# A trunk layer on eight cores: weights as the stationary fp32 operand instead of the moving, split one

**Profile.** The page is one execution under the profiler, slowest core; times in us unless marked ns, Lnnn a source line. Parts: engine busy times, 40 slices in busy tenths (PEclk is TensorE's granted clock), DMA queues, the critical chain, the costliest instruction groups (busy, mean ns, idle before and its releaser), DMA issues.

```text
span 254.0 us, 3043 instructions; the slowest of 8 cores (249.4 to 254.0 us)
## 1 busy us (share of the span) xinstructions
PE 224.9 (89%) x986; PEld 132.8 (52%) x986; DVE 215.6 (85%) x252; ACT 183.1 (72%) x226; POOL 34.4 (14%) x29
## 2 busy tenths in 40 slices
PE   1599999857999996899999989999999999999990
PEld 1376554424766642546664645566664545547750
DVE  0688958899999798889999999999877879888894
ACT  1779768855858691699665798887685676686793
POOL 5105000081340398000000000000000000000001
PEclk9999999999999999999999999999999999999998
DMA  6999999999999999999999999999999999999801
GB/s 140 305 315 344 325 324 350 314 294 344 321 341 299 343 326 299 324 341 339 335 341 332 296 317 335 348 341 329 344 301 312 324 349 340 337 344 316 274 26 46
DMA packets 22231, 77.96 MB, mean 307 GB/s; under 512 B 2796, under 2 KB 2796, under 8 KB 22216
## 3 DMA queue, kind: packets, MB, share of 16 engines
q1 hardware_dynamic: 21684, 77.23, 93.3%
q0 software_dynamic: 304, 0.36, 0.4%
q10 hardware_dynamic: 228, 0.18, 0.3%
HBM read 77.42 MB, written 0.34 MB: 306 GB/s over the span
## 4 chain that ended last, share of the span: by engine, by line
DMA 44%; DVE 22%; PE 18%; ACT 10%; issue 4%; SPq 2%; ACTq 0%
DMA w_raw<-in_slabs_dram 44%; DVE w_lo L649 19%; ACT w_hi L507 6%; PE z L322 5%; PE z L317 4%; PE z L318 4%; PE acc L322 2%; PE acc L318 2%; PE acc L317 2%; SPq L289 1%; ACT L533 1%; ACT L529 1%; ACT silu L529 0%; ACT x_tok L568 0%; SPq L281 0%
## 5 line engine op out<-in xcount | busy, mean ns | idle before, releaser
L649 DVE TENSOR_TENSOR w_lo<-w_raw,w_hi 128x1024 fp32r<-128x1024 f32 (+1 forms) x156 | 185.3, 1221 | 25.6 <-ACT w_hi L507 24.4
L507 ACT CAST w_hi<-w_raw 128x1024 fp32r<-128x1024 f32 (+1 forms) x156 | 150.7, 994 | 43.0 <-DMA w_raw<-in_slabs_dram 39.3
L317 PE MATMUL z<-w_hi,xg_hi 128*72 128x512 f32 (+2 forms) x112 | 46.5, 415 | 5.3 <-ACT w_hi L507 5.2
L322 PE MATMUL z<-w_lo,xg_hi 128*72 128x512 f32 (+2 forms) x112 | 37.8, 413 | 8.5 <-DVE w_lo L649 8.1
L318 PE MATMUL z<-w_hi,xg_lo 128*72 128x512 f32 (+2 forms) x112 | 45.2, 403 | 0.0
L317 PE MATMUL z<-w_hi,a_hi 128*72 128x512 f32 (+1 forms) x112 | 42.2, 381 | 0.4 <-ACT w_hi L507 0.4
L318 PE MATMUL z<-w_hi,a_lo 128*72 128x512 f32 (+1 forms) x112 | 41.7, 377 | 0.0
L322 PE MATMUL z<-w_lo,a_hi 128*72 128x512 f32 (+1 forms) x112 | 33.5, 386 | 2.0 <-DVE w_lo L649 1.4
L322 PEld LDWEIGHTS z<-w_lo,xg_hi 128*72 128x72 f32 (+2 forms) x112 | 15.9, 154 | 23.4 <-DVE w_lo L649 17.3
L317 PEld LDWEIGHTS z<-w_hi,xg_hi 128*72 128x72 f32 (+2 forms) x112 | 17.4, 156 | 17.4 <-ACT w_hi L507 8.7
L322 PEld LDWEIGHTS z<-w_lo,a_hi 128*72 128x72 f32 x112 | 14.1, 141 | 15.2 <-DVE w_lo L649 9.8
(11 more groups left out here) (119 smaller groups left out, 174.1 us busy)
## 6 DMA issues: line engine op xcount, KB each, us to landing
w_raw<-in_slabs_dram SPq DMA_DIRECT2D x144, 512.0 KB, 15.8
w_raw<-in_slabs_dram SPq DMA_DIRECT2D x4, 256.0 KB, 15.5
xt<-in_x_t_dram SPq DMA_DIRECT2D x2, 256.0 KB, 5.5
ws<-in_ws_t_dram POOLq DMA_DIRECT2D x1, 288.0 KB, 8.9
out_y_dram<-u SPq DMA_DIRECT2D x1, 144.0 KB
out_y_dram<-u ACTq DMA_DIRECT2D x1, 144.0 KB
col<-in_cols_dram ACTq DMA_DIRECT2D x1, 36.0 KB, 4.2
out_v_dram<-v POOLq DMA_DIRECT2D x1, 32.0 KB, 6.7
```

Of the source, the lines that this page charges most:

```text
L317: pe.matmul(out, hi[:, k], w_hi[:, n % RING, c], start=k == first_k, stop=False)
L322: done = pe.matmul(out, hi[:, k], w_lo[:, n % RING, c], start=False, stop=k == last_k)
L507: act.copy(w_hi[:, s % RING, at], w_raw[:, s % RAW, at]).then_inc(hi_ready, 1)
L649: dve.tensor_tensor(w_lo[:, s % RING, at], w_raw[:, s % RAW, at], fbits(w_hi[:, s % RING, at]), ALU.subtract).then_inc(lo_ready, 1)
```

**Starting point.**

| what | before |
|---|---|
| timed, median of 3 (range) | 259.38 us (257.71 to 260.18) |
| profiled execution, span of the slowest core | 254.0 us |
| all cores | 249.4 to 254.0 us |
| busy: PE, PEld, DVE, ACT | 224.9, 132.8, 215.6, 183.1 us |
| chain that ended last: DMA, DVE, PE, ACT | 44%, 22%, 18%, 10% |
| moved | 77.96 MB, mean 307 GB/s |

**Computes.**

```
xn = rmsnorm(x, norm_mix)
u, v, B, C, h, gA, gB = split(xn @ w_in)            # 1024 x 7168
u, v = gelu(u), layernorm(gelu(v))
a = u * (tril(w_s[g]) @ v + b_s[g])                 # 8 groups of 128 columns
bconv = B * causal_conv3(concat(state, C * h))
m = sigmoid(gA) * (a @ w_pa) + sigmoid(gB) * (bconv @ w_pb)
x = x + m @ w_o                                     # three of 1024 x 1024
x = x + (silu(xn2 @ w_gate) * (xn2 @ w_up)) @ w_down    # xn2 = rmsnorm(x, norm_ffn); 1024 x 2816
y = rmsnorm(x, norm_final)
```

**Patch.** The rounding, the subtracting, the transposes and the hi and lo operands are gone; all products are plain fp32. A 128x128 tile of a weight is the stationary operand, the 72 own tokens (76 for C and h, which need the conv's earlier rows) pass, and the result has features on partitions, as the next product needs it. Only v keeps tokens as stationary operand and 512 weight columns moving. The sums of squares of the three norms are products with a matrix of ones, and the norm's factor is multiplied into xn and x2n before the products, not after them. The raw ring has 15 slots, freed by TensorE itself. The products with w_down all follow the whole FFN hidden layer.

```diff
-W = 512
-KS = 4
-SLAB = KS * W
+KF = D_FF // P
...
-RAW = 6
-RING = 4
+RAW = 15
...
-        w_raw = sb("w_raw", [P, RAW, SLAB])
-        w_hi = sb("w_hi", [P, RING, SLAB], F32R)
-        w_lo = sb("w_lo", [P, RING, SLAB], F32R)
+        w = sb("w", [P, RAW, SLAB])
...
         @block.sync
-                        sp.wait_ge(lo_ready, pieces_to(before - 1) + (i + 1) * pieces(before) // 2)
+                    sp.wait_ge(unit_used, n - RAW + 1)
...
         @block.tensor
+            def tiles(name, moving):
+
+                rows, out = rows_of(name), psum(name)
...
+                for j in range(tiles_of(name)):
+                    n, first = FIRST_UNIT[name] + j // 2, j % 2 * KD * P
+                    for k in range(KD):
+                        at = first + k * P
+                        piece_there(n, at)
+                        if name in ("C0", "gate0") and j == 0 and k % KS == 0:
+                            pe.wait_ge(x_ready if name == "C0" else x2_ready, k // KS + 1)
+                        last = pe.matmul(out[:, j, :], w[:, n % RAW, at:at + P], moving[:, k, 0:rows],
+                                         start=k == 0, stop=k == KD - 1)
+                    if j % 2:
+                        last.then_inc(unit_used, 1)
...
+            def v_block(name):
...
+                    last = pe.matmul(z[:, bank(name), :], xn[:, k, :], w[:, n % RAW, at:at + W],
+                                     start=k == 0, stop=k == KD - 1)
...
-                    last = pe.matmul(out, ws[:, g, :], v[:, g * P:(g + 1) * P], start=True, stop=True)
+                    last = pe.matmul(out, v[:, g * P:(g + 1) * P], ws[:, g, :], start=True, stop=True)
...
+            def sum_squares(out, src, ks, first, final):
+
+                for k in ks:
+                    last = pe.matmul(out, ones[:], src[:, k, :], start=k == first, stop=k == final)
+                return last
+
+            def down(name):
...
+                for k in range(KF):
+                    n, at = FIRST_UNIT[name] + k // (KF // 2), k % (KF // 2) * P
+                    piece_there(n, at)
+                    last = pe.matmul(out, w[:, n % RAW, at:at + P], hid[:, k, :], start=k == 0, stop=k == KF - 1)
...
+            for name in ("C0", "h0", "C1", "h1"):
+                tiles(name, xn)
+            for name in ("v0", "v1"):
+                v_block(name)
+            for name in ("u0", "u1", "B0", "B1"):
+                tiles(name, xn)
+            mixing()
+            for name in ("gA0", "gA1", "gB0", "gB1"):
+                tiles(name, xn)
...
+            pe.wait_ge(m_made, 2)
+            tiles("wo0", m)
+            tiles("wo1", m)
...
+            for n in range(2):
+                pe.wait_ge(sq2_made, n + 1)
+                last = sum_squares(sum_2, squares, range(n * KS, (n + 1) * KS), 0, KD - 1)
+            last.then_inc(stat_done, 1)
+            for b in range(len(FF_TILES)):
+                tiles(f"gate{b}", x2n)
+                tiles(f"up{b}", x2n)
+            pe.wait_ge(h_made, len(FF_TILES))
+            for n in range(KD):
+                down(f"down{n}")
```

More of the change, by code:

```diff
@@ L76 @@
[L76 to L91, removed]
@@ L143 @@
-NORM_MIX, NORM_FFN, CONV_W, STATE = 0, KD, 2 * KD, 2 * KD + TAPS * KD
+SLAB = 2048
+KS = 4
+W = 512
+HALF_F = KF // 2 * P
+IN_AT = {name: n * D for n, name in enumerate(("u", "v", "B", "C", "h", "gA", "gB"))}
+BLOCKS = ["C0", "h0", "C1", "h1", "v0", "v1", "u0", "u1", "B0", "B1", "gA0", "gA1", "gB0", "gB1",
+          "pa0", "pb0", "pa1", "pb1", "wo0", "wo1"]
+FF_TILES = [4, 4, 4, 4, 4, 2]
+FF_LAST = len(FF_TILES) - 1
+for _b in range(len(FF_TILES)):
+    BLOCKS += [f"gate{_b}", f"up{_b}"]
+BLOCKS += [f"down{_n}" for _n in range(KD)]
@@ new lines, with kind_of, number_of, tiles_of @@
+MATRIX = {"pa": "w_pa", "pb": "w_pb", "wo": "w_o", "gate": "w_gate", "up": "w_up"}
+def kind_of(name):
+    return name.rstrip("0123456789")
+def number_of(name):
+    return int(name[len(kind_of(name)):])
+def tiles_of(name):
+    return FF_TILES[number_of(name)] if kind_of(name) in ("gate", "up") else 4
+def units_of(name):
+    return 2 if kind_of(name) in ("v", "down") else tiles_of(name) // 2
+FIRST_UNIT, UNITS = {}, 0
+for _name in BLOCKS:
+    FIRST_UNIT[_name] = UNITS
+    UNITS += units_of(_name)
@@ new lines, with block_end, edges, loads_to @@
+FIRST_DOWN = FIRST_UNIT["down0"]
+def block_end(name):
+    return FIRST_UNIT[name] + units_of(name)
+WHOLE = (0, SLAB)
+HALVES = (0, SLAB // 2, SLAB)
+def edges(n):
+    if n < FIRST_DOWN:
+        return HALVES if n < 2 else WHOLE
+    if n == UNITS - 1:
+        return (0, 5 * P, 8 * P, HALF_F)
+    return (0, HALF_F)
+def pieces(n):
+    return len(edges(n)) - 1
+RAW = 15
+MAX_PIECES = 3
+def loads_to(n, i):
+    return sum(pieces(m) > i for m in range(n % RAW, n + 1, RAW))
+Z_BANKS = 5
+NORM_MIX, NORM_FFN, NORM_FINAL = 0, KD, 2 * KD
@@ L166, in trunk_kernel @@
         lnb = sb("lnb", [P, D])
[L167 to L170, removed]
+        col = sb("col", [P, COLS])
+        gain = sb("gain", [P, NORMS])
+        ws = sb("ws", [P, GROUPS, OWN])
+        bs = sb("bs", [P, GROUPS, OWN])
+        u = sb("u", [P, KD, OWN])
+        c_sb = sb("c_sb", [P, KD, CONV])
         xc = sb("xc", [P, KD, CONV])
+        halo = sb("halo", [P, KD, 2 * HALO])
+        left = sb("left", [P, KD, 2 * HALO])
@@ L183, in trunk_kernel @@
-        ident = sb("ident", [P, P])
+        gates = sb("gates", [P, 2, KD, OWN])
+        a = sb("a", [P, KD, OWN])
+        m = sb("m", [P, KD, OWN])
+        m_b = sb("m_b", [P, KS, OWN])
+        x2 = sb("x2", [P, KD, OWN])
+        x2n = sb("x2n", [P, KD, OWN])
+        silu = sb("silu", [P, 2, KS, OWN])
+        hid = sb("hid", [P, KF, OWN])
+        y = sb("y", [P, KD, OWN])
+        ones = sb("ones", [P, P])
+        ms = sb("ms", [P, P])
+        root = sb("root", [P, P])
+        inv = sb("inv", [P, P])
@@ L210, in trunk_kernel @@
-        turn_ps = ctx.enter_context(nc.psum_tensor("turn_ps", [P, 2, W], F32))
+        var_eps = sb("var_eps", [P, 1])
+        v_root = sb("v_root", [P, 1])
+        v_inv = sb("v_inv", [P, 1])
+        v_step = sb("v_step", [P, 1])
+        v_fac = sb("v_fac", [P, 1])
+        v_rstd = sb("v_rstd", [P, 1])
+        eps = sb("eps", [P, 1])
+        spare = sb("spare", [P, 1])
+        ga, gb = gates[:, 0], gates[:, 1]
+        lng_row = hid[0:1].rearrange("p k n -> p (k n)")[:, 0:D]
+        lnb_row = gates[0:1].rearrange("p s k n -> p (s k n)")[:, 0:D]
@@ L212, in sem @@
+        bs_line = silu[0:1].rearrange("p s k n -> p (s k n)")
+        z = ctx.enter_context(nc.psum_tensor("z", [P, Z_BANKS, W], F32))
+        stat = ctx.enter_context(nc.psum_tensor("stat", [P, W], F32))
+        mix = ctx.enter_context(nc.psum_tensor("mix", [P, 2, W], F32))
+        sum_x, sum_2, sum_3 = stat[:, 0:P], stat[:, P:P + OWN], stat[:, 2 * P:2 * P + OWN]
         def sem(name):
             return ctx.enter_context(nc.semaphore(name))
-        raw_loaded = [[sem(f"raw_loaded{n}_{i}") for i in range(2)] for n in range(RAW)]
@@ L216, in trunk_kernel @@
-        last_loaded = [sem(f"last_loaded{i}") for i in range(2)]
+        loaded = [[sem(f"loaded{n}_{i}") for i in range(MAX_PIECES)] for n in range(RAW)]
+        unit_used = sem("unit_used")
         xt_loaded = [sem(f"xt_loaded{i}") for i in range(2)]
[L218 to L221, removed]
+        cols_loaded, ws_loaded, bs_loaded = sem("cols_loaded"), sem("ws_loaded"), sem("bs_loaded")
@@ L247, in bank @@
         def bank(name):
-            return BLOCKS.index(name) % 4
-        def turn_bank(t, rows=OWN, blocks=KS):
-            n = TURNS.index(t) % 2
-            return turn_ps[:, n, 0:blocks * rows].rearrange("p (k n) -> p k n", k=blocks)
-        def blocks_of(t):
-            return FFN_WIDTH[int(t[1:])] // P if t[0] == "h" else KS
-        def pair(t):
-            n, k = int(t[-1]), KS
-            if t[0] == "h":
-                k = blocks_of(t)
-                return h_hi[:, n % 2, 0:k, :], h_lo[:, n % 2, 0:k, :]
-            hi, lo = {"a": (a_hi, a_lo), "B": (b_hi, b_lo), "m": (m_hi, m_lo)}[t[0]]
-            return hi[:, n * KS:(n + 1) * KS, :], lo[:, n * KS:(n + 1) * KS, :]
@@ L266, in fbits, with rows_of, psum, four @@
-        def fbits(ap):
-            return ap.bitcast(F32)
+            return BLOCKS.index(name) % Z_BANKS
+        def rows_of(name):
+            return CONV if kind_of(name) in ("C", "h") else OWN
+        def psum(name, tiles=None):
+            n, k = rows_of(name), tiles or tiles_of(name)
+            return z[:, bank(name), 0:k * n].rearrange("p (k n) -> p k n", k=k)
         def half(n):
             return slice(n * W, (n + 1) * W)
+        def four(n):
+            return slice(n * KS, (n + 1) * KS)
@@ L272, in trunk_kernel, with spread_cols, spread_tokens @@
+        def spread_cols(first, k, n):
+            return gain[:, first:first + k].rearrange("p (k n) -> p k n", n=1).to_broadcast((P, k, n))
+        def spread_tokens(k, n):
```

(325 more changed lines are left out.)

513 lines of the change are left out of this document (64 added, 449 removed).

**Outcome.** The edit cost 70.9% of the run time.

The changed kernel takes 442.01 us (median of 4 runs, 441.74 to 442.18) against 258.62 us before: 1.709 times as long (95% interval 1.704 to 1.714). The forecast was 287 us, at most 303.

What follows compares the result with a forecast made beforehand. TensorE was to bound with a stream of 252 to 263 us; with 12, 2, 7 and 6 us around it the span was 279 to 290 us, timed runs having lain 5 us above it before. Forecast 287 us, range 271 to 303.

Steps and rivals of the forecast that it cites:

- two microseconds for a slow clock at the start: Around TensorE's stream, at the kernel's start: a slow clock was to cost 2 us.
- 7 us for the merge and the second norm: Between TensorE's products: 7 us for the merge and the second norm, in which TensorE has nothing else.
- The pace of a pass: In TensorE's weight products: two passes per fp32 tile, the load setting the pace, 0.107 to 0.112 us each.
- The direction: Whole kernel: slower by over 1%, chance 0.83, as TensorE's 252 to 263 us exceed what the weight transfers need.
- The rest of the sum: Whole kernel: TensorE's stream and the estimates around it gave a span of 279 to 290 us; timed runs 5 above before.
- The passes with weight tiles: On TensorE: 1,088 weight tiles of 128x128, two passes each, were to take 233 to 244 us.
- the first products: At the kernel's head: 12 us until the first norm is done.
- the timed runs: Whole kernel: timed runs lay 5 us above the span in the kernel before.
- The v blocks: On TensorE: 32 passes of 512 moving columns at 0.43 us each add 14 us.
- The other side: Weight loads on TensorE at 0.06 us a pass, the stream bounds, kernel 246 us; faster by over 1%: 0.13.
- Its 155 us for TensorE: In the case of a faster kernel: TensorE needs about 155 us if loads go at 0.06 us a pass.

**Why the prediction was wrong.**

- **The step that failed: two microseconds for a slow clock at the start.** The forecast of 287 us counted 2 us for a slow clock at the start and nothing after it; so it took TensorE to have its full clock from then on. In the kernel before that was so: its products of 512 columns started 0.43 us apart at first, and 0.23 us apart from 17 us on.

```profile
16.22 0.63 PE L318 MATMUL z<-w_hi,xg_lo 128*128 128x512 f32 x1
16.65 0.62 PE L322 MATMUL z<-w_lo,xg_hi 128*128 128x512 f32 x1
...
17.34 0.39 PE L318 MATMUL z<-w_hi,xg_lo 128*128 128x512 f32 x1
17.57 0.39 PE L322 MATMUL z<-w_lo,xg_hi 128*128 128x512 f32 x1
```

  In the changed kernel the clock was low for 54 us at the start and from 173 us to the end. This is the main cause of the outcome: with products of 512 columns, whose results nobody uses, put into TensorE's four pauses and nothing else changed, the kernel took 293.0 us instead of 442.0. The stages give the same sum: at the low clock C and h cost 26 us more (54.9 against 28.7), w_o 12, w_gate and w_up 72 (150.4 against 78.8), w_down 36, and the second and third norm's sums 3.5, together 150 us.
- **What drops it.** The clock fell at a pause of 1.04 us ahead of w_o, in which VectorE makes m from the last product. With that pause alone left empty the clock fell right behind it, and the kernel took 307.8 us, 15 us more than with all four filled; the wide products in the next pause raised the clock again. With wide products ahead of C and h alone, the pause came 27 us sooner, and so did the fall. The forecast counted pauses by their own length, 7 us for the merge and the second norm. They were 3.6 us (1.0 and 2.5), but the low clock behind the first of them, which nothing raised again, cost 124 us. Whether the 2.5 us of the second norm would drop the clock by themselves was not tried, nor whether narrow products in the pause would keep it.
- **The pace of a pass was nearly right.** The forecast had two passes for an fp32 product, the load of 128 columns setting the pace, at 0.107 to 0.112 us each. Measured were 0.112 to 0.115 us at full clock, no change when 128 columns passed instead of 72, and 0.063 us when only 64 columns were loaded. The Trainium skill's page "TensorE: Matmul & The Clock Gate", section "LDWEIGHTS (loading the stationary operand)", has a load's time go by its columns at 1.2 per ns; for 128 columns that is an estimate of 0.107 us. The trace agrees at full clock, with 5 ns more. At the low clock the trace shows 0.214 us for the same load, twice the page's time, and there the measurement decides.
- **The direction was right for the reason given, though it is the smaller part.** TensorE became the bound and its loads longer than the stream: at full clock the kernel still takes 293.0 us against 255.9 for the kernel before on the same chip, 37 us more. Of the 183 us that the change cost, the loads' pace and the stages around it are 34 to 37 us, the clock 149.
- **The rest of the sum.** It lay at 284 to 295 us for a kernel at full clock, and that kernel measured 293. In part this is luck, since errors cancelled. The passes with weight tiles took 249 us at full clock, not 233 to 244, partly because there are 1,104 tiles and not 1,088 (the groups show 2,208 passes; 3.6 us), and the first products started at 14.0 us instead of 12. Against that the pauses at the merge and the second norm took some 4 us with their fillers, not 7, and the timed runs lay 2 us above the span, not 5. The v blocks took 13.9 us at full clock, as forecast. The weights are 76.5 MB, not 75.5.
- **The other side.** The forecast's way to a faster kernel, in which plain fp32 weights load at the pace of the 72 columns that pass, is refuted: it would have needed 0.06 us a pass, which only loads of 64 columns came near. Its 155 us for TensorE are 150 by its own terms (2,176 passes of 0.06 us, and 19 us for the rest).

**What to carry to other kernels.**

Whoever makes a weight the stationary operand pays for its load, not for the few columns that pass: here 0.112 us per 128x128 pass and two passes in fp32, 247 us for 72.4 MB of weights (1,104 tiles of 64 KB). The transfers need less: the queue that carried all weights was busy for 93.3% of 254 us before, which is 237 us. Take the clock into the sum as a state, not as a start-up cost: ask what TensorE does on either side of each pause, since here one microsecond without work, between narrow products, halved the pace of the 260 us behind it. The row of the granted clock beside the price of one and the same instruction in two stages shows it at once, and filling the pause with wide work that nobody uses tests it in one run.

**What was not expected of the hardware.**

- TensorE without a pause isn't enough to raise the clock: 54.5 us of C and h, busy throughout by the profile, passed at 0.50. The v blocks raised it within 3.5 us. Once it was up, 79 us of equally narrow products without a pause kept it (with all pauses filled, w_gate and w_up, from 164.66 to 243.3 us, at 0.112 us a pass).
- The kernel before paused longer without a fall of the clock. Its timeline has, between products of 512 columns (in brackets the idle time ahead):

```profile
55.86 0.70 PE L322 MATMUL z<-w_lo,xg_hi 128*76 128x512 f32 x2 [1.72 <-DVE w_lo L649]
59.19 0.69 PE L322 MATMUL z<-w_lo,xg_hi 128*76 128x512 f32 x2 [1.70 <-DVE w_lo L649]
```

  and its clock stood at 1.00 from 20 to 60 us. So a pause was harmless here among wide products, and a shorter one costly among narrow ones. Which property of the products makes the difference was not tried: they differ in moving columns, in the load before each pass, and in their type (fp32r before, fp32 after).
- The clock's record can start wrong. In the changed kernel four cores show 1.00 in the stretch of C and h (mean over the span 0.697 to 0.699 instead of 0.629 to 0.631), but the 256 passes there took the same 54.9 us on core 2, which shows 1.00, as on core 3, which shows 0.50, and all eight spans agree within 0.8 us. The kernel before shows 1.00 from its first microsecond, also where its products started 0.43 us apart. The pace of the passes decides.
